# Sample values of the second differential group made inside the first group's attention

## The chip, the cores and the metric

One core of a Trainium2 chip runs the whole program. The metric is the device time of one execution in microseconds; lower is better. TensorE (PE in the profile) multiplies matrices and writes PSUM, which has eight banks; VectorE (DVE) and ScalarE (ACT) read PSUM and work elementwise; GpSimd (POOL) does small elementwise work; SyncE (SP) issues most transfers. Each engine takes its instructions in the order in which they were written and waits on semaphores for the others.

## The reference

Two layers of a diffusion backbone over 1024 sample tokens and 128 prompt tokens of width 1024. In each layer four mixers read the same normalised input. The one that matters here is differential attention, with four heads, each with two score maps:

```python
def diff_blocks(q, k, v, lam):
    def blk(qb):
        s = jnp.einsum('bqhsd,bkhsd->bhsqk', qb, k).astype(jnp.float32) * scale
        p = jax.nn.softmax(s, axis=-1)
        a = (p[:, :, 0] - lam * p[:, :, 1]).astype(v.dtype)
        return jnp.einsum('bhqk,bkhd->bqhd', a, v)
...
z = h @ lp['w_in']      # d_v, the values of this mixer, are 256 of its columns
```

The keys and values are 128 cached tokens and the 1024 sample tokens; the prompt tokens attend to themselves.

## The kernel before

A layer is a sequence of stages: filters, Hyena convolution, and then three attentions, `mla`, `gqa` and the differential one. The differential attention runs as two groups, `diff0` and `diff1`, of two heads each, since the scratch space holds the queries and keys of two heads only. For each group there is a projection stage (queries, keys, half a gate) and then `diff_attention(grp)`, of which every engine has its own version: TensorE's from line 1084, ScalarE's from line 1554, VectorE's from line 2147. A barrier ends each stage but the last.

The values of all four heads lie in one area, `VV`, a row of 256 columns for each of ten key tiles: the first 128 columns for `diff0`, the other 128 for `diff1`. The prompt tile's values come from `prompt_values`, the cached ones by a transfer. The eight sample tiles' values are computed inside the attention itself: `sample_values(grp, half, first)` (line 851) computes two tiles, 128 columns each, into PSUM bank 7, and is called in steps 0 to 3 of the group's attention by `VALUE_FILL` (line 148). After two calls the bank holds four tiles; `keep_samples(half)` (line 1598) copies these to `VV` on ScalarE, half 0 in step 1 and half 1 in step 3.

Attention runs in steps `g`. A unit is one head of one query tile of 128 queries; there are 18 units in a group, and a block is the two units of a tile. In step `g` the engines do

- the two score maps of unit `g`, each of 128 x 1152 in three banks, with two sets of banks in turn (TensorE, `scores`; map `x` waits for the exponential of map `x - 2`),
- for each map the maximum (VectorE, `maxima`) and the exponential with its sum (ScalarE, `exps`),
- for the unit before, the mix of the two maps (VectorE, `mix`, with a factor from GpSimd),
- for units `g - 2` and `g - 3`, the transposes of nine tiles in three pieces (TensorE, `turn`, into banks 6 and 7) and the copies to SBUF (ScalarE, `take`),
- in every second step, for a block `n`, the value products (TensorE, `values(n)`, bank 7, columns 0 to 127, in step 2n + 4), and their read-out (VectorE, `read_out(n)`, behind the maxima and the mix of the step).

Bank 7 is thus used by pieces of transposes, by the value products, by the fills and by `head_squares`; `take_bank(7, ...)` makes TensorE wait until its last content has been read. After the last units, steps 18 to 20 of `diff0` also run the first three projections of `diff1`.

Of the transfers, `LAST_JOB` (line 55) says which job of TensorE must be done before a weight slot is overwritten: the second half of the output weights takes the slot that holds the weights of `diff_vg`, from which the values and the differential gate are computed.

TensorE's order in a step, as written:

```python
if g < len(units): scores(g, 0)
if g % 2: turn(g - 3, 1)
if g < len(units): scores(g, 1)
if g in VALUE_FILL: ...
turn(g - 3, 2)
if g % 2: turn(g - 2, 1)
turn(g - 2, 0)
for n in due(grp, g): values(n)
```

Of the kernel before, what the change touches and what calls it, by code (L numbers as in the profile page):

```python
# [37 lines left out]
P = 128  # L38
D = 1024
KD = D // P  # L40
DEPTH = 2
NT = 8
# [4 lines left out]
GW = 256  # L47
# [7 lines left out]
SLOT = {c: n % 2 for n, c in enumerate(STREAM)}  # L55
# [2 lines left out]
            ("hy0", 0): ("u", 3, 2), ("hy1", 0): ("gate", "hy", NT),  # L58
            ("mla", 0): ("proj", "mla", NT), ("mla_gate", 0): ("gate", "mla", 1, 2),
            ("gqa", 0): ("proj", "gqa", NT), ("gqa_gate", 0): ("gate", "gqa", 1, 2),  # L60
            ("diff", 0): ("proj", "diff1", NT), ("diff_vg", 0): ("v", "diff1", 1)}
PARTS = ((0, 512), (512, 512), (1024, 128))
TWO_PI = 2.0 * math.pi

# [40 lines left out]
VV = KA + 4 * NKEY * P  # L105
# [42 lines left out]
VALUE_FILL = {0: (0, 0), 1: (0, 2), 2: (1, 0), 3: (1, 2)}  # L148
# [200 lines left out]
def program(nc, I, outs, known=None):  # L349
    with ExitStack() as ctx:  # L350
        ctx.enter_context(nc.allow_non_contiguous_dma(reason="a few short parameter columns"))
        S = Signals(nc, ctx, known)
        K = Banks(S, known)
# [27 lines left out]
        def at(off, *shape, parts=P, base=0):  # L381

            v = R[base:base + parts, off:off + int(np.prod(shape))]
            if len(shape) == 1:
                return v
            g = "abcd"[:len(shape)]
            return v.rearrange(f"p ({' '.join(g)}) -> p {' '.join(g)}", **dict(zip(g, shape)))
# [18 lines left out]
        bank = [psum[:, 512 * i:512 * (i + 1)] for i in range(8)]  # L406
# [4 lines left out]
        hT = at(HT, KD, TOK)  # L411
        oT = at(OT, KD, TOK)
        W = at(W0, 2, KD, WC)
# [245 lines left out]
        def _(pe):  # L659
# [31 lines left out]
            for l in S.layers():  # L691
# [25 lines left out]
                for o in (1, 0):  # L717
                    for t in FILTER_ORDER:
                        ps = claim(("f3", o, t), K.next())
# [341 lines left out]
                def out_product(t, half):  # L1061
# [19 lines left out]
                            last = mm(ps[:, :], o_low[t % 3][:, k, :], wh, False, k == KD - 1)  # L1081
                    last.then_inc(*K.done(("y", t, half)))

                def diff_attention(grp):


                    units, steps = UNITS[grp], tail_step(grp)
                    released = {}

                    def take_bank(b, after):  # L1090

                        if b in released:
                            pe.wait_ge(*released[b])
                        released[b] = after

                    def scores(u, s):

                        n, i, _ = units[u]
                        t, x = BLOCKS[grp][n][0][0], 2 * u + s
                        if x >= 2:  # L1100
                            pe.wait_ge(*S.at("exps", (grp, x - 2)))
                        for j, (c, w) in enumerate(chunks(t)):
                            last = mm(bank[3 * (x % 2) + j][:, 0:w], q_parts[0:96, 2 * i + s, t * P:(t + 1) * P],
                                      k_parts[0:96, 2 * i + s, c:c + w])
                        last.then_inc(*S.up("scores", (grp, x)))

                    def turn(u, j):

                        if not (0 <= u < len(units) and j < pieces(grp, u)):
                            return  # L1110
                        number, b = piece_number(grp, u, j), turn_bank(grp, u, j)
                        pe.wait_ge(*S.at("mixed", (grp, u)))
                        kts = key_tiles(grp, units[u][0])[4 * j:4 * j + 4]
                        take_bank(b, S.at("turned_scalar", (grp, number)))
                        for a in range(len(kts)):
                            last = flip(bank[b][:, a * P:(a + 1) * P], at(PROB[grp] + (u % 4) * 1152 + (4 * j + a) * P, P))
                        last.then_inc(*S.up("turned", (grp, number)))

                    def values(n):

                        kts = key_tiles(grp, n)
                        take_bank(7, S.at("read_out", (grp, n)))
                        if n == 0:
                            pe.wait_ge(*K.emptied(("v", "diff", NT)))
                            pe.wait_ge(*K.emptied(("v", grp, 1)))
                        pe.wait_ge(*S.at("turned_scalar", (grp, piece_number(grp, 2 * n + 1, pieces(grp, 2 * n + 1) - 1))))
                        for kt in kts:
                            for i in range(2):
                                prob = at(SLOTS[grp], 4, TT, P)[:, slot(grp, 2 * n + i), kts.index(kt), :]
                                for w in range(2):  # L1130
                                    row0, vc = 64 * i + 32 * w, P * int(grp[4]) + 64 * i + 32 * w
                                    last = mm(bank[7][row0:row0 + 32, 0:P], at(VV + kt * GW + vc, 32), prob,
                                              kt == kts[0], kt == kts[-1])
                        last.then_inc(*S.up("values", (grp, n)))

                    def head_squares(b):

                        n0, n1 = HEADS_NORMED[b]
                        pe.wait_ge(*S.at("head_squares", (grp, b)))
                        take_bank(7, S.at("roots_begun", (grp, b)))  # L1140
                        mm(bank[7][:, 0:(n1 - n0) * P], halves[:, :], at(DQ, (n1 - n0) * P), True, False)
                        for k in range(n1 - n0):
                            last = mm(bank[7][:, k * P:(k + 1) * P], at(TH["diff"] + k * P, P), ident[:, :],
                                      False, k == n1 - n0 - 1)
                        last.then_inc(*S.up("squares_summed", (grp, b)))

                    for w in K.settled():
                        pe.wait_ge(*w)
                    for g in range(steps):
                        if g < len(units):  # L1150
                            scores(g, 0)
                        if g % 2:
                            turn(g - 3, 1)
                        if g < len(units):
                            scores(g, 1)
                        if g in VALUE_FILL:
                            half, first = VALUE_FILL[g]
                            if first == 0:
                                take_bank(7, K.emptied(("v", grp, half)))
                            sample_values(grp, half, first)  # L1160
                        for b in normed(g - 1):
                            head_squares(b)
                        turn(g - 3, 2)
                        if g % 2:
                            turn(g - 2, 1)
                        turn(g - 2, 0)
                        for n in due(grp, g):
                            values(n)
                        if grp == "diff0" and g == len(units):
                            pe.wait_ge(*S.at("exps", (grp, 2 * g - 2)))  # L1170
                            pe.wait_ge(*S.at("exps", (grp, 2 * g - 1)))
                        if grp == "diff0" and len(units) <= g < len(units) + 3:
                            diff_project("diff1", g - len(units), [g - len(units)])
                        if grp == "diff1" and g in OUT_AHEAD:
                            out_product(*OUT_AHEAD[g])
# [125 lines left out]
        def _(act):  # L1301
# [23 lines left out]
            for l in S.layers():  # L1325
# [228 lines left out]
                def diff_attention(grp):  # L1554
# [51 lines left out]
                    for g in range(tail_step(grp)):  # L1606
                        take(g - 3, 0)
                        take(g - 3, 1)
                        if g % 2 == 0:
                            take(g - 3, 2)  # L1610
                        if g < len(units):
                            exps(g, 0)
                        if g == 3:
                            keep_samples(1)
                        for b in normed(g - 1):
                            head_roots(b)
                        if g % 2:
                            take(g - 3, 2)
                        if g < len(units):
                            exps(g, 1)  # L1620
                        if g == 1:
                            keep_samples(0)
                        if grp == "diff1" and 20 <= g < 24:
                            round_weights((g - 20) // 2, g % 2)
                        if grp == "diff1" and g == 22:
                            round_output(3)
                        if grp == "diff1" and g in OUT_AHEAD:
                            out_square(*OUT_AHEAD[g])
# [7 lines left out]
                for i in range(TT + 3):  # L1636
# [24 lines left out]
                    if 1 <= i <= TT + 1:  # L1661
                        t = i - 1
# [97 lines left out]
        def _(v):  # L1760
# [49 lines left out]
            for l in S.layers():  # L1810
# [336 lines left out]
                def diff_attention(grp):  # L2147
# [20 lines left out]
                    def read_out(n):  # L2168

                        v.wait_ge(*S.at("values", (grp, n)))  # L2170
                        nc.vector.tensor_copy(at(DD + n % 4 * P, P), bank[7][:, 0:P]).then_inc(*S.up("read_out", (grp, n)))

                    def head_norm(b):

# [424 lines left out]
```

## Time and profile before

| | us |
|---|---|
| median of three runs | 2402.87 |
| lowest and highest run | 2402.76, 2410.17 |
| profiled execution, its own time | 2401.12 |
| its span, first to last instruction | 2399.3 |
| TensorE busy in the span | 2247.4 |
| VectorE busy | 1291.8 |
| ScalarE busy | 942.4 |

The `diff0` attention of layer 0 runs from about 854 to 958 us of the span, that of `diff1` begins at about 1004; in layer 1 the copies of the fills stand at 2051.3 and 2061.8 (`diff0`) and at 2199.6 and 2210.2 (`diff1`), in the same pattern. In the trace all matmuls stand on line 666 (`mm`) and all transposes on line 670 (`flip`), the helpers that issue them; they are told apart by their shapes. One call of `mm` with two float32 operands shows as two instructions. The value products of a block are the 72 instructions of form 128*32, a fill of two tiles is 32 instructions of form 128*128 with 128 columns, a score map is three of form 96*128 with 384 columns. PE durations overlap: matmuls are pipelined and their ends are modelled.

### The profile page before, as it was taken

The numbers are of one execution on the slowest core, as the hardware profiler recorded it, in microseconds if no ns is written. First come the engines' busy times: TensorE is split into PE (matmuls) and PEld (weight loads), VectorE is DVE, ScalarE is ACT, GpSimd is POOL, SyncE is SP. The second block draws the span as 40 slices with busy tenths as digits, with TensorE's granted clock in tenths as the row PEclk, the third lists the DMA queues.
The fourth block names the chain that finished last, engine by engine and source line by source line (L and its number), as shares of the span: only waits on it lengthen the run. The fifth ranks groups of instructions, "written<-read, shape, count | busy, mean of one in ns | idle before, by whom it ended". The sixth has DMA issues, their size and how long they took to land. (4 is left out here: it accounts for less than half of the span.)

```text
span 2399.3 us, 36442 instructions
## 1 busy us (share of the span) xinstructions
PE 2247.4 (94%) x14536; PEld 1589.9 (66%) x14536; DVE 1291.8 (54%) x2418; ACT 942.4 (39%) x1939; POOL 307.1 (13%) x458
## 2 busy tenths in 40 slices
PE   6999999899999998989999999999999999889898
PEld 4656765685567776864866576657854777768657
DVE  3642764554656465583546247545645654855732
ACT  2422113553255265483224221135521652744721
POOL 0410001000100013022324000010011000220323
PEclk9999999999999999999999999999999999999999
DMA  7600100100020000113275001000001100002022
GB/s 241 243 36 29 57 18 1 55 2 15 13 67 2 4 5 7 37 37 133 79 254 224 29 1 57 19 32 24 2 15 38 42 2 6 4 7 72 2 88 88
DMA packets 75039, 124.93 MB, mean 52 GB/s; under 512 B 25778, under 2 KB 38962, under 8 KB 73332
## 3 DMA queue, kind: packets, MB, share of 16 engines
q1 hardware_dynamic: 73816, 121.64, 14.7%
q8 instruction: 117, 1.92, 0.3%
q10 hardware_dynamic: 1056, 0.96, 0.2%
q14 instruction: 50, 0.41, 0.1%
HBM read 105.38 MB, written 17.20 MB: 51 GB/s over the span
## 5 line engine op out<-in xcount | busy, mean ns | idle before, releaser
L666 PE MATMUL psum<-arena 128*32 128x128 f32 (+9 forms) x9392 | 1480.0, 388 | 57.4 <-issue 13.6
L666 PEld LDWEIGHTS psum<-arena 128*32 128x32 f32 (+3 forms) x9392 | 922.2, 150 | 540.3 <-issue 410.1
L670 PE MATMUL psum<-ident,arena 128*128 128x128 f32 (+1 forms) x2248 | 333.6, 278 | 67.3 <-ACT arena L1586 30.2
L1767 DVE TENSOR_TENSOR arena<-arena 128x32 f32<-128x32 f32 (+10 forms) x686 | 307.5, 494 | 111.2 <-ACT arena L1462 42.6
L670 PEld LDWEIGHTS psum<-ident,arena 128*128 128x128 f32 (+1 forms) x2248 | 252.2, 140 | 153.9 <-issue 103.4
L666 PE MATMUL psum<-k_parts,q_parts 96*128 96x384 f32 (+2 forms) x1000 | 268.9, 364 | 15.9 <-ACT arena L1497 4.7
L2061 DVE TENSOR_REDUCE st<-psum 128x1 f32<-128x1152 f32 (+1 forms) x144 | 177.9, 1237 | 55.2 <-PE psum L666 54.9
L2156 DVE TENSOR_REDUCE st<-psum 128x1 f32<-128x1152 f32 (+1 forms) x144 | 174.6, 1236 | 51.6 <-PE psum L666 51.3
L666 PEld LDWEIGHTS psum<-k_parts,q_parts 96*128 96x128 f32 (+1 forms) x1000 | 169.3, 192 | 34.2 <-issue 16.9
L1497 ACT ACTIVATE arena<-psum,st 128x1152 f32<-128x1152 f32 (+1 forms) x144 | 162.4, 1128 | 53.8 <-DVE st L2061 46.3
L1767 DVE TENSOR_TENSOR arena<-psum,arena 128x512 f32<-128x512 f32 (+2 forms) x104 | 57.2, 564 | 231.6 <-PE psum L666 231.6
L1512 ACT COPY arena<-psum 128x512 f32<-128x512 f32 (+1 forms) x244 | 102.0, 432 | 186.2 <-PE psum L670 186.1
L1572 ACT ACTIVATE arena<-psum,st 128x1152 f32<-128x1152 f32 (+1 forms) x144 | 162.3, 1128 | 27.6 <-DVE st L2156 26.7
L2369 POOL TENSOR_TENSOR arena<-arena 128x512 f32<-128x512 f32 (+4 forms) x74 | 135.8, 1845 | 191.9 <-ACT arena L1332 82.3
L2369 POOL TENSOR_TENSOR st<-st,minus 128x1 f32<-128x1 f32 x72 | 42.6, 592 | 738.6 <-ACT arena L1572 738.6
L2075 DVE COPY arena<-psum 128x512 f32<-128x512 f32 (+1 forms) x156 | 93.7, 612 | 28.6 <-PE psum L670 28.6
L1586 ACT COPY arena<-psum 128x512 f32<-128x512 f32 (+1 forms) x200 | 90.2, 469 | 41.7 <-PE psum L670 40.7
L2166 DVE SCALAR_TENSOR_TENSOR arena<-arena,st 128x1152 f32<-128x1152 f32 (+1 forms) x72 | 96.0, 1334 | 11.7 <-POOL st L2369 11.7
L1928 DVE SCALAR_TENSOR_TENSOR arena<-arena,hcw 128x1024 f32<-128x1024 f32 x24 | 30.8, 1285 | 124.2 <-ACT arena L1416 123.8
L1535 ACT ACTIVATE arena<-psum 128x512 f32<-128x512 f32 x36 | 21.5, 598 | 172.0 <-PE psum L666 172.0
L2369 POOL TENSOR_TENSOR st<-st,mhalf 128x1 f32<-128x1 f32 (+2 forms) x72 | 56.2, 780 | 240.4 <-DVE st L1772 240.3
L1696 ACT CAST q_parts<-psum 96x512 fp32r<-96x512 f32 (+1 forms) x54 | 31.7, 588 | 117.0 <-PE psum L670 116.5
(149 smaller groups left out, 1707.3 us busy)
## 6 DMA issues: line engine op xcount, KB each, us to landing
arena<-in_ada_w SPq DMA_DIRECT2D x12, 2048.0 KB, 8.7
arena<-in_w_in SPq DMA_DIRECT2D x10, 2048.0 KB, 8.3
arena<-in_x SPq DMA_DIRECT2D x18, 512.0 KB, 5.6
out_xs<-arena SPq DMA_DIRECT2D x18, 512.0 KB, 2.6
arena<-out_xs SPq DMA_DIRECT2D x18, 512.0 KB, 5.7
arena<-in_w_out SPq DMA_DIRECT2D x4, 2048.0 KB, 7.9
spectrum_kept<-arena SPq DMA_DIRECT2D x2, 2304.0 KB, 8.4
arena<-spectrum_kept SPq DMA_DIRECT2D x2, 2304.0 KB, 8.6
```

Of the source, the lines that this page charges most:

```text
L666: return nc.tensor.matmul(out, lhsT, rhs, start=start, stop=stop)
L670: return nc.tensor.transpose(out, src, ident[0:n, 0:n])
L1497: nc.scalar.activation(at(buf, nk, w), psum[:, 512 * b0:512 * (b0 + nk)].rearrange("p (c n) -> p c n", c=nk)[:, :, 0:w], ACT.Exp, bias=st[ ...
L1512: nc.scalar.copy(at(SLOTS[grp] + slot(grp, u) * 1152 + 512 * j, nk * P), bank[b][:, 0:nk * P]).then_inc(*S.up("turned_scalar", (grp, number)))
L1572: nc.scalar.activation(at(buf, nk, w), psum[:, 512 * b0:512 * (b0 + nk)].rearrange("p (c n) -> p c n", c=nk)[:, :, 0:w], ACT.Exp, bias=st[ ...
L1586: nc.scalar.copy(at(SLOTS[grp] + slot(grp, u) * 1152 + 512 * j, nk * P), bank[b][:, 0:nk * P]).then_inc(*S.up("turned_scalar", (grp, number)))
L1767: return nc.vector.tensor_tensor(out, a, b, op)
L2061: nc.vector.tensor_reduce(st[:, 16 + x % 4:17 + x % 4], psum[:, 512 * b0:512 * (b0 + nk)].rearrange("p (c n) -> p c n", c=nk)[:, :, 0:w], ...
L2075: nc.vector.tensor_copy(at(SLOTS[grp] + slot(grp, u) * 1152 + 512 * j, nk * P), bank[b][:, 0:nk * P]).then_inc(*S.up("turned_vector", (grp ...
L2156: nc.vector.tensor_reduce(st[:, 16 + x % 4:17 + x % 4], psum[:, 512 * b0:512 * (b0 + nk)].rearrange("p (c n) -> p c n", c=nk)[:, :, 0:w], ...
L2166: nc.vector.scalar_tensor_tensor(p0, p1, c, p0, ALU.mult, ALU.add).then_inc(*S.up("mixed", (grp, u)))
L2369: return nc.gpsimd.tensor_tensor(out, a, b, op)
```

## The change

The sample values of `diff1` are computed during the attention of `diff0`. After `values(n)` for n from 0 to 7 a new function `next_values(n)` computes tile n's 128 columns for `diff1` (eight calls of `mm`) into columns 128 to 255 of bank 7. VectorE's `read_out(n)` waits for both, copies the value products as before, and then copies the new values to `VV`. The next user of bank 7 waits for this second copy. In `diff1` the fills in steps 0 to 3 and the two copies on ScalarE are gone. `diff0` keeps its own. The slot of `diff_vg` counts as free after the last gate product of `diff1`.

```diff
--- before.py
+++ after.py
@@ -58,7 +58,7 @@
             ("hy0", 0): ("u", 3, 2), ("hy1", 0): ("gate", "hy", NT),
             ("mla", 0): ("proj", "mla", NT), ("mla_gate", 0): ("gate", "mla", 1, 2),
             ("gqa", 0): ("proj", "gqa", NT), ("gqa_gate", 0): ("gate", "gqa", 1, 2),
-            ("diff", 0): ("proj", "diff1", NT), ("diff_vg", 0): ("v", "diff1", 1)}
+            ("diff", 0): ("proj", "diff1", NT), ("diff_vg", 0): ("gate", "diff", 1, 2)}
 PARTS = ((0, 512), (512, 512), (1024, 128))
 TWO_PI = 2.0 * math.pi
 
@@ -1081,6 +1081,14 @@
                             last = mm(ps[:, :], o_low[t % 3][:, k, :], wh, False, k == KD - 1)
                     last.then_inc(*K.done(("y", t, half)))
 
+                def next_values(t):
+
+                    ps = claim(("v", "diff1", t), [7])
+                    for k in range(KD):
+                        last = mm(ps[:, P:2 * P], hT[:, k, t * P:(t + 1) * P], W[:, SLOT["diff_vg", 0], k, P:2 * P],
+                                  k == 0, k == KD - 1)
+                    last.then_inc(*K.done(("v", "diff1", t)))
+
                 def diff_attention(grp):
 
 
@@ -1122,7 +1130,7 @@
                         take_bank(7, S.at("read_out", (grp, n)))
                         if n == 0:
                             pe.wait_ge(*K.emptied(("v", "diff", NT)))
-                            pe.wait_ge(*K.emptied(("v", grp, 1)))
+                            pe.wait_ge(*K.emptied(("v", grp, 1 if grp == "diff0" else NT - 1)))
                         pe.wait_ge(*S.at("turned_scalar", (grp, piece_number(grp, 2 * n + 1, pieces(grp, 2 * n + 1) - 1))))
                         for kt in kts:
                             for i in range(2):
@@ -1153,7 +1161,7 @@
                             turn(g - 3, 1)
                         if g < len(units):
                             scores(g, 1)
-                        if g in VALUE_FILL:
+                        if grp == "diff0" and g in VALUE_FILL:
                             half, first = VALUE_FILL[g]
                             if first == 0:
                                 take_bank(7, K.emptied(("v", grp, half)))
@@ -1166,6 +1174,9 @@
                         turn(g - 2, 0)
                         for n in due(grp, g):
                             values(n)
+                            if grp == "diff0" and n < NT:
+                                next_values(n)
+                                released[7] = K.emptied(("v", "diff1", n))
                         if grp == "diff0" and g == len(units):
                             pe.wait_ge(*S.at("exps", (grp, 2 * g - 2)))
                             pe.wait_ge(*S.at("exps", (grp, 2 * g - 1)))
@@ -1610,7 +1621,7 @@
                             take(g - 3, 2)
                         if g < len(units):
                             exps(g, 0)
-                        if g == 3:
+                        if grp == "diff0" and g == 3:
                             keep_samples(1)
                         for b in normed(g - 1):
                             head_roots(b)
@@ -1618,7 +1629,7 @@
                             take(g - 3, 2)
                         if g < len(units):
                             exps(g, 1)
-                        if g == 1:
+                        if grp == "diff0" and g == 1:
                             keep_samples(0)
                         if grp == "diff1" and 20 <= g < 24:
                             round_weights((g - 20) // 2, g % 2)
@@ -2168,7 +2179,13 @@
                     def read_out(n):
 
                         v.wait_ge(*S.at("values", (grp, n)))
+                        ahead = grp == "diff0" and n < NT
+                        if ahead:
+                            v.wait_ge(*K.full(("v", "diff1", n)))
                         nc.vector.tensor_copy(at(DD + n % 4 * P, P), bank[7][:, 0:P]).then_inc(*S.up("read_out", (grp, n)))
+                        if ahead:
+                            nc.vector.tensor_copy(at(VV + n * GW + P, P), bank[7][:, P:2 * P]
+                                                  ).then_inc(*K.drained(("v", "diff1", n)))
 
                     def head_norm(b):
 
```

## Rows read from the trace of the kernel before

**Rows 1.** The page's busy times: us, share of the span, instructions.

```profile
PE 2247.4 (94%) x14536; PEld 1589.9 (66%) x14536; DVE 1291.8 (54%) x2418; ACT 942.4 (39%) x1939; POOL 307.1 (13%) x458
```

**Rows 2.** Table of stretches, busy us by engine: steady diff0 block, diff1 opening step.

```profile
884.70:893.43 8.73, 7.38 (x103) 5.69 (x103) 8.19 (x8) 7.55 (x15) 1.84 (x6) 1.00 0.01 3
...
1008.90:1013.55 4.65, 4.65 (x40) 4.65 (x39) 3.78 (x3) 2.60 (x5) 0.95 (x3) 1.00 0.00 0
```

**Rows 3.** Timeline, steady diff0 block: start, us, instruction, idle before it, releaser.

```profile
894.55 0.47 PEld L666 LDWEIGHTS psum<-k_parts,q_parts 96*128 96x128 f32 x3 [0.29 <-ACT arena L1572]
...
896.16 2.17 PE L666 MATMUL psum<-arena 128*32 128x128 f32 x72
...
898.26 0.79 PE L666 MATMUL psum<-k_parts,q_parts 96*128 96x384 f32 x3
...
898.48 0.28 DVE L2171 COPY arena<-psum 128x128 f32<-128x128 f32 x1
...
899.09 2.72 DVE L2156 TENSOR_REDUCE st<-psum 128x1 f32<-128x1152 f32 x2 [0.33 <-PE psum L666]
...
900.54 1.22 ACT L1572 ACTIVATE arena<-psum,st 128x1152 f32<-128x1152 f32 x1
...
901.91 1.23 ACT L1572 ACTIVATE arena<-psum,st 128x1152 f32<-128x1152 f32 x1
...
903.27 0.47 PEld L666 LDWEIGHTS psum<-k_parts,q_parts 96*128 96x128 f32 x3 [0.28 <-ACT arena L1572]
```

**Rows 4.** Timeline around the opening of diff1: gate products, a fill, second copy.

```profile
1001.09 1.95 PE L666 MATMUL psum<-arena 128*128 128x128 f32 x16
...
1005.46 3.73 PE L666 MATMUL psum<-arena 128*128 128x128 f32 x32
...
1024.45 0.58 ACT L1602 COPY arena<-psum 128x512 f32<-128x512 f32 x1 [2.26 <-PE psum L666]
```

**Rows 5.** Timeline, opening of diff1: maxima, exponentials, scores, mix, first copy.

```profile
1005.14 2.62 DVE L2156 TENSOR_REDUCE st<-psum 128x1 f32<-128x1152 f32 x2 [1.30 <-PE psum L666]
...
1006.54 1.22 ACT L1572 ACTIVATE arena<-psum,st 128x1152 f32<-128x1152 f32 x1 [1.14 <-DVE st L2156]
...
1008.95 1.31 PE L666 MATMUL psum<-k_parts,q_parts 96*128 96x384 f32 x6
...
1012.31 1.41 DVE L2166 SCALAR_TENSOR_TENSOR arena<-arena,st 128x1152 f32<-128x1152 f32 x1
...
1018.95 0.58 ACT L1586 COPY arena<-psum 128x512 f32<-128x512 f32 x1 [0.51 <-PE psum L670]
...
1020.88 1.22 ACT L1572 ACTIVATE arena<-psum,st 128x1152 f32<-128x1152 f32 x1
...
1027.12 2.62 DVE L2156 TENSOR_REDUCE st<-psum 128x1 f32<-128x1152 f32 x2 [3.56 <-PE psum L666]
```

**Rows 6.** Timeline, later diff0 blocks: fifth, seventh and eighth.

```profile
917.34 0.79 PE L666 MATMUL psum<-k_parts,q_parts 96*128 96x384 f32 x3
...
918.42 2.61 DVE L2156 TENSOR_REDUCE st<-psum 128x1 f32<-128x1152 f32 x2
...
932.94 3.81 PE L666 MATMUL psum<-arena 128*32 128x128 f32 x72
...
940.95 5.82 PE L666 MATMUL psum<-arena 128*32 128x128 f32 x88
```

**Rows 7.** Table of stretches: granted clock (PEclk, third number from the end).

```profile
427.50:431.50 4.00, 1.67 (x12) 1.14 (x11) 3.64 (x14) 1.35 (x4) 0.00 (x0) 1.00 0.42 83
...
431.50:434.50 3.00, 3.00 (x7) 1.79 (x6) 0.69 (x1) 0.40 (x2) 0.29 (x1) 0.50 1.03 395
...
932.90:936.80 3.90, 3.90 (x75) 3.46 (x73) 0.99 (x1) 0.79 (x3) 1.39 (x3) 0.56 0.01 2
```

## The prediction

> **What bounds the kernel now.** I read the page's shares first: TensorE is busy 94% of the span, VectorE 54% [rows 1]. That is an average over stages, so it doesn't say what a TensorE microsecond costs in the two stretches which this change touches, and I went there by the table of stretches. In a steady block of the first differential group (one query tile, two units, four score maps) TensorE is busy 7.38 of 8.73 us and VectorE 8.19 [rows 2]; in the opening of the second group, where its sample values are made today, TensorE is busy in all of the 4.65 us of one step while VectorE works 3.78 [rows 2]. So the opening is TensorE's, and in the steady block it has 1.35 us of idle time. By shares alone the move looks right. The timeline of one steady block says otherwise, and there the reader should follow who waits for whom [rows 3]:
>
> - 894.55: TensorE starts the second score map of unit g, released by ScalarE's exponential (L1572);
> - behind it on TensorE stand two transposes and then the value products, 72 instructions in 2.17 us from 896.16;
> - 898.26: right behind them, the first score map of the next unit;
> - 899.09: VectorE's maximum of that map, after 0.33 us of idle time that TensorE ended; two maxima take 2.72 us;
> - 900.54 and 901.91: the two exponentials, each 0.1 us after its maximum;
> - 903.27: the next block's second score map, released by the second exponential, 8.72 us after 894.55.
>
> This loop closes on itself and holds the value products. Its waits are all hand-overs (0.29, 0.33, 0.28 us), none is slack. VectorE is busy in nearly all of the block and yet waits for TensorE at the one place that counts.
>
> **The change, part by part.** *Added, in the first group.* After each of eight blocks' value products come 8 calls, which the trace shows as 16 instructions of 128 columns. A fill of two tiles is 32 such instructions in 3.73 us, and such sixteen alone took 1.95 [rows 4]. Chained behind other work I take half a fill: 3.73 / 2 = 1.87 us. They stand between 896.16's products and 898.26's scores, inside the loop. Everything behind them on TensorE's queue moves by 1.87: the scores at 898.26, so the maximum at 899.09, so the exponential at 900.54. TensorE's later wait for ScalarE's copy inside the odd step would shrink, but the branch through VectorE is no shorter, so this returns nothing. Cost 1.87 us a block.
>
> Three blocks are not like this one [rows 6]. In the fifth, VectorE starts its maxima at 918.42 with no idle time, 1.08 us after the scores' start where the others need 0.83: 0.25 us of slack there. In the seventh the products take 3.81 us at the lower clock, and TensorE is what all wait for. In the eighth TensorE runs 5.82 us in one piece, products and next group's projection. Both pay in full. Sum for the first group: 8 x 1.87 - 0.25 = 14.7 us a layer.
>
> *The read-out.* VectorE now waits for the eight new products too, with the next maxima behind it on its queue, and then makes a second copy of 128x128, 0.28 us like the first [rows 3]. It is hidden: the maxima behind it need scores that start where the new products end and take 0.83 us to arrive (898.26 to 899.09), and two copies take 0.56. If that cover of 0.27 us were gone, each block would pay up to the 0.28 us of the second copy, 2.2 us a layer; below nothing it can't go, as it only adds work. Bank 7's next user on TensorE, a transpose, stands behind two more score maps, later than both copies. The new claim of the bank waits for a drain one block old: nothing.
>
> *Removed, in the second group's opening.* Four fills of 3.73 us go, and the two copies of 0.58 us on ScalarE with the 2.26 us that it sat waiting for the second [rows 4]. What is late next? VectorE. It starts at 1005.14 and reaches unit 4 at 1027.12 [rows 5]. Before that stand four pairs of maxima (2.62 us) and three mixes (1.41): 4 x 2.62 + 3 x 1.41 = 14.71, which is a floor at 1019.85; the saving can't pass 7.3 us. To the floor I add the waits that stay. Unit 1's first score map needs the first exponential (1006.54 + 1.22, a hand-over of 0.13 as at 903.27, and 0.83 to arrive: 1008.72), 0.96 us after VectorE is free. Unit 3's second map stands on TensorE behind a transpose that needs ScalarE's copy of the one before: unit 2's second exponential ends at 1016.7 in this schedule, the copy (0.58) at 1017.4, the map starts at 1017.9 behind the transpose and arrives at 1018.7, where VectorE was free at 1018.05: 0.65. Unit 4's first map, behind two more transposes, comes 0.25 late. That gives 1019.85 + 1.86 = 1021.7, a saving of 5.4 us. On ScalarE nothing in this is longer than before, where from that first copy to unit 3's exponential it took 1018.95 to 1020.88 with the transpose in between.
>
> All this holds at the full clock, 2.4 GHz. The fills are also what keeps TensorE working in the opening: without them it would do 1.31 us of scores [rows 5] in each step of 2.62 + 1.41 = 4.0 us. In one place TensorE had been busy 1.67 of 4.00 us, and then the granted clock stood at 0.50, that is 1.2 GHz [rows 7]; in another the 72 products took 3.81 in place of 2.17 us at such a clock [rows 6, 7], a factor of 1.76. With that factor on the opening's scores (0.79 to 1.39 a map) and transposes, three maps lie on the path, and the hand schedule reaches unit 4 at 1023.6: the saving is 3.5 us. If one more steady piece runs at the lower clock it gives back another 3.81 - 2.17 = 1.6: 1.9 us. So the saving lies between 1.9 and 5.4; I take 3.5, as the opening without fills is nearest to the stretch of rows 7.
> The Trainium skill ("TensorE: Matmul & The Clock Gate", section "HAM oscillation — how this bites in real kernels") states that waits between short bursts of matmuls bring the throttled clock back. By that rule the opening runs at 1.2 GHz and the net is the one below; without it the net would be 18.6 us. The trace agrees so far as rows 7 go; no run here shows an opening without fills.
>
> *Moved and waits.* The second half of the output weights is now loaded after the second group's gate products, not after its fills, some 20 us sooner (those products end at 1003.0, the last fill at 1024.4 [rows 4]), and is needed 18 units later: nothing. The second group's first value products wait for the last of the new copies, long done: nothing. No other DMA is moved past anything.
>
> **The sum.** Per layer 14.7 - 3.5 = 11.2 us; two layers 22.4. Against the profiled execution's 2401.12 us (span 2399.3): 2423.5. The median of the runs is 2402.87, 1.75 higher: 2425.3, and I say 2425.
>
> **The rivals.**
> *Hidden, so faster.* If VectorE, at 8.19 of 8.73 us, sets the block's pace, the new products fit beneath it. Wholly hidden they cost nothing and the openings give 2 x 5.4: 2402.9 - 10.8 = 2392. It decides from the point at which VectorE has 1.87 us of its own work left when the scores arrive. For it speak VectorE's share and TensorE's idle 1.35 us; against it the 0.33 us of idle time before 899.09: there VectorE has no work left already. Half of this: TensorE's own work becomes the bound, 7.38 + 1.87 = 9.25 against 8.73, 0.52 us a block, 8 x 0.52 - 5.4 = -1.2 a layer, 2400.5. That would need its hand-over waits to vanish.
> *The clock stays up.* Saving 5.4, net 9.3 a layer: 2402.9 + 18.6 = 2421.5. For it: no row shows this opening without fills, and its level is open. Against it: rows 7.
> *Dearer.* The copy's cover fails (2.2 a layer) and the lower clock reaches into the steady blocks (saving 1.9): 14.7 + 2.2 - 1.9 = 15.0, two layers 30: 2433.
> *It doesn't shorten the opening.* If ScalarE's chain of copies and exponentials holds unit 4 back as the fills did, the saving is near 1: 27 us, 2430. Rows 5 speak against it: VectorE's waits there were ended by TensorE, the last of them, before unit 4, after 3.56 us.
>
> **How the numbers follow.** Forecast 2422 to 2428: 0.45. Clock up: 0.20. Dearer, and opening not shortened: 0.20 together. Half hidden: 0.09. Hidden: 0.06. The range leaves out the last two and holds the bounds of the clock: a place where it falls or no longer falls (the seventh block has one such in layer 0) is worth 1.6 us either way: 2414 to 2434. A measurement of this kernel can tell 0.3%, 7.2 us, from no change; so slower by more is 0.86, within 0.09, faster 0.05.
>
> **What would show it.** In the changed kernel's steady block: sixteen instructions behind the 72, and the distance from one block's products to the next 10.6 us in place of 8.7 (a distance of 9.3 or less says hidden); VectorE's idle time before the first maximum grown, both copies inside it. In the opening: unit 4's first maximum 16 to 19 us after the first, not 22, and a granted clock below 1.00 there. Wrong if the blocks keep 8.7 us, or if the clock never falls and the opening gains more than 7 us.

## The result and the profile after

The changed kernel takes 2426.18 us (median of six runs, 2423.03 to 2427.64) against 2403.67 us for the kernel before (six runs, 2400.82 to 2410.17). The ratio is 1.0089, with a 95% interval of 1.0078 to 1.010: slower by 22.5 us. The forecast was 2425. The profiled execution took 2425.03 us with a span of 2423.2, which is 23.9 us more than the span of before.

The page's busy times of the changed kernel:

```profile
PE 2261.3 (93%) x14536; PEld 1599.4 (66%) x14536; DVE 1294.9 (53%) x2434; ACT 939.8 (39%) x1935; POOL 307.0 (13%) x458
```

Against [rows 1] the number of TensorE's instructions is the same, VectorE has 16 more (two layers of eight copies) and ScalarE four fewer. The same TensorE work stands at another place, and it takes 23.9 us more. Where they went shows in the steady block of the first group. Timeline of the changed kernel (start, us, instruction, idle time before it and its releaser), which answers to [rows 3]:

```profile
887.67 0.47 PEld L666 LDWEIGHTS psum<-k_parts,q_parts 96*128 96x128 f32 x3 [0.28 <-ACT arena L1583]
...
889.28 4.15 PE L666 MATMUL psum<-arena 128*32 128x128 f32 x88
...
891.39 1.86 PEld L666 LDWEIGHTS psum<-arena 128*128 128x128 f32 x16 [0.20 <-issue]
...
893.20 0.77 PE L666 MATMUL psum<-k_parts,q_parts 96*128 96x384 f32 x3
893.55 0.29 DVE L2185 COPY arena<-psum 128x128 f32<-128x128 f32 x1 [1.85 <-PE psum L666]
...
893.75 0.28 DVE L2187 COPY arena<-psum 128x128 f32<-128x128 f32 x1
...
894.01 2.62 DVE L2167 TENSOR_REDUCE st<-psum 128x1 f32<-128x1152 f32 x2
...
895.46 1.22 ACT L1583 ACTIVATE arena<-psum,st 128x1152 f32<-128x1152 f32 x1 [0.43 <-DVE st L2167]
...
900.26 5.27 PE L666 MATMUL psum<-arena 128*32 128x128 f32 x88
```

The 72 value products have become 88 instructions. The weights of the sixteen new ones start at 891.39, those of the score map behind them at 893.17, so they hold TensorE's queue for 1.78 us. VectorE meanwhile stands idle for 1.85 us, ended by TensorE; before, its copy showed no idle time ahead of it. From one block's value products to the next it is now 10.52 us (889.28 less 878.77, the products one block earlier, is 10.51), where it was 8.73 [rows 2]. The block after 889.28 is longer still, 10.98 us, and the products at its end (900.26) take 5.27 instead of 4.15: there the granted clock was low. Table of stretches of the changed kernel (stretch, length, busy us of PE, PEld, DVE, ACT and POOL, then granted clock, DMA share and GB/s): a steady stretch, three stretches in the first group, and the openings of the second group in both layers:

```profile
885.00:893.00 8.00, 6.59 (x104) 5.46 (x103) 6.38 (x5) 6.90 (x13) 1.84 (x6) 1.00 0.01 3
...
899.10:902.60 3.50, 3.35 (x48) 2.90 (x52) 3.11 (x3) 3.15 (x6) 0.42 (x2) 0.51 0.02 5
943.50:947.00 3.50, 3.24 (x38) 2.38 (x42) 1.71 (x2) 2.35 (x8) 2.07 (x6) 0.51 0.03 7
...
1022.00:1039.10 17.10, 13.15 (x41) 10.18 (x42) 13.46 (x11) 12.18 (x21) 3.62 (x12) 0.50 0.20 75
2131.00:2135.00 4.00, 4.00 (x42) 3.19 (x44) 3.69 (x4) 3.42 (x8) 0.93 (x3) 0.57 0.00 0
2220.00:2237.20 17.20, 12.80 (x40) 9.81 (x41) 13.57 (x12) 12.21 (x21) 3.35 (x10) 0.50 0.23 86
```

Both openings now run some 17 us at half rate (1.2 GHz). Whole openings of layer 0, from the first maximum of the second group to that of unit 4, before and after (two kernels, same table):

```profile
1005.14:1027.12 21.98, 20.98 (x170) 20.03 (x168) 14.56 (x11) 13.23 (x23) 2.85 (x10) 1.00 0.06 17
```

```profile
1020.31:1038.51 18.20, 13.06 (x42) 9.75 (x41) 14.56 (x12) 12.21 (x22) 3.18 (x10) 0.55 0.28 106
```

TensorE issues 128 instructions fewer, and the opening is only 3.78 us shorter. Its timeline says why it isn't more:

```profile
1020.31 2.62 DVE L2167 TENSOR_REDUCE st<-psum 128x1 f32<-128x1152 f32 x2 [1.31 <-PE psum L666]
...
1023.07 2.59 PE L666 MATMUL psum<-k_parts,q_parts 96*128 96x384 f32 x6 [2.26 <-ACT arena L1583]
...
1024.43 2.62 DVE L2167 TENSOR_REDUCE st<-psum 128x1 f32<-128x1152 f32 x2 [1.50 <-PE psum L666]
...
1035.05 2.46 PE L670 MATMUL psum<-ident,arena 128*128 128x128 f32 x9
...
1035.29 1.36 DVE L2167 TENSOR_REDUCE st<-psum 128x1 f32<-128x1152 f32 x1 [1.25 <-PE psum L666]
...
1038.51 2.62 DVE L2167 TENSOR_REDUCE st<-psum 128x1 f32<-128x1152 f32 x2 [0.54 <-PE psum L666]
```

TensorE waits 2.26 us for an exponential at 1023.07, and the pair of score maps behind that wait takes 2.59 us, where it took 1.31 [rows 5]. VectorE, which should now set the pace, still waits for TensorE: 1.50, 1.25 and 0.54 us, at the three places where the prediction's schedule for the full clock had 0.96, 0.65 and 0.25.

To account for the span I took the first maximum of each group as the mark. Of before in layer 0 the first group's stands at 855.23 and the second's is in [rows 5]; of layer 1:

```profile
2042.58 2.62 DVE L2156 TENSOR_REDUCE st<-psum 128x1 f32<-128x1152 f32 x2 [0.69 <-PE psum L666]
...
2190.85 2.62 DVE L2156 TENSOR_REDUCE st<-psum 128x1 f32<-128x1152 f32 x2 [1.29 <-PE psum L666]
```

In the changed kernel, beside 1020.31 above:

```profile
855.32 2.62 DVE L2167 TENSOR_REDUCE st<-psum 128x1 f32<-128x1152 f32 x2 [0.72 <-PE psum L666]
...
2055.28 2.62 DVE L2167 TENSOR_REDUCE st<-psum 128x1 f32<-128x1152 f32 x2 [0.73 <-PE psum L666]
...
2218.77 2.62 DVE L2167 TENSOR_REDUCE st<-psum 128x1 f32<-128x1152 f32 x2 [1.29 <-PE psum L666]
```

| us | layer 0 | layer 1 |
|---|---|---|
| first maximum of the first group to that of the second, before | 149.91 | 148.27 |
| the same, after | 164.99 | 163.49 |
| difference | +15.08 | +15.22 |
| first maximum of the second group to its last read-out, before | 104.70 | 106.35 |
| the same, after | 102.53 | 102.34 |
| difference | -2.17 | -4.01 |

Together +24.1; all else, the start among it, is -0.2. In layer 0 the second group gives back 1.6 of its 3.8 us near its end, where a block falls to the lower clock that didn't before; in layer 1 both kernels have such a place.

### The profile page after: what moved, and what is told of

Its sections match the earlier page's. It is cut to its first block and busy times, and to the rows that moved or that the text cites. A ratio compares the mean times of both kernels' runs of the same rounds, so it can differ in the third digit from the quotient of the medians.

```text
span 2423.2 us, 36464 instructions
## 1 busy us (share of the span) xinstructions
PE 2261.3 (93%) x14536; PEld 1599.4 (66%) x14536; DVE 1294.9 (53%) x2434; ACT 939.8 (39%) x1935; POOL 307.0 (13%) x458
## 5 line engine op out<-in xcount | busy, mean ns | idle before, releaser
L666 PE MATMUL psum<-arena 128*32 128x256 f32 (+9 forms) x9392 | 1486.7, 390 | 57.5 <-issue 13.6
L670 PEld LDWEIGHTS psum<-ident,arena 128*128 128x128 f32 (+1 forms) x2248 | 257.3, 142 | 150.4 <-issue 96.9
L666 PE MATMUL psum<-k_parts,q_parts 96*128 96x384 f32 (+2 forms) x1000 | 275.9, 372 | 26.2 <-ACT arena L1583 10.7
```

The source lines that it names most:

```text
L666: return nc.tensor.matmul(out, lhsT, rhs, start=start, stop=stop)
L670: return nc.tensor.transpose(out, src, ident[0:n, 0:n])
```

## The experiments

The theory: the sixteen instructions lengthen a loop that TensorE, VectorE and ScalarE close together, so the first group pays their whole time, and the opening gives back less than it could, since the clock falls in it. Rivals: the read-out (its wait and second copy) is what the blocks pay for, and the clock has no part in the opening.

**The two halves apart: the added work alone.** The new products are made and `diff1`'s own fills stay, so the values are computed twice (`ahead` is a job name of its own). In parts, against the changed kernel:

```diff
-                    ps = claim(("v", "diff1", t), [7])
+                    ps = claim(("ahead", t), [7])
...
-                        if grp == "diff0" and g in VALUE_FILL:
+                        if g in VALUE_FILL:
...
-                        if grp == "diff0" and g == 3:
+                        if g == 3:
                             keep_samples(1)
```

> The second group's values are made twice: ahead, in the first group's attention, as in the changed kernel, and again by the fills in the second group's opening, as before. So only the added part acts. Theory (the loop): each block of the first group is 10.5 us in place of 8.7, the opening of the second group stays at 22.0 us from first maximum to unit 4's, and with 15.1 us a layer the time is 2403.7 + 30 = 2434 us (2430 to 2438). Rival (the opening never paid, and the whole net of 22.5 us is the added part): 2426 us.

Measured: 2433.86 us against 2404.96, ratio 1.012 (1.0103 to 1.0138), +28.9 us. Timeline, value products of three blocks in a row:

```profile
889.54 4.15 PE L666 MATMUL psum<-arena 128*32 128x128 f32 x88
...
900.06 4.15 PE L666 MATMUL psum<-arena 128*32 128x128 f32 x88
...
910.58 4.15 PE L666 MATMUL psum<-arena 128*32 128x128 f32 x88
```

Blocks of 10.52 us, at the full clock. The first group's stage in layer 0 runs from 855.55 to 1017.88, 162.33 us, with no place at the lower clock; against 148.27 the price is 14.06 us. The opening is the old one (table of stretches):

```profile
1017.88:1039.86 21.98, 20.97 (x170) 20.03 (x168) 14.55 (x11) 13.19 (x23) 2.87 (x10) 1.00 0.06 18
```

**The removal alone.** The kernel before without `diff1`'s fills and copies:

```diff
-                        if g in VALUE_FILL:
+                        if grp == "diff0" and g in VALUE_FILL:
...
-                        if g == 3:
+                        if grp == "diff0" and g == 3:
                             keep_samples(1)
```

> The kernel before without the fills of the second group; the sample values of that group are left out. So only the removed part acts. Theory (saving at the lower clock): unit 4's first maximum 18.2 us after the first in place of 22.0, granted clock near 0.5 in the opening, first group's blocks 8.7 us; 2 x 3.8 saved: 2396 us (2393 to 2400, as a clock drop moves in or out). Rival (full clock, VectorE's floor): 16.6 us, 2393 us. Rival (no saving of its own): 2404 us.

Measured: 2398.03 us, ratio 0.9966 (0.9953 to 0.9979), -6.9 us. With the run above, +28.9 - 6.9 = +22.0: the two halves add up to the change's 22.5. Opening of layer 0 (table of stretches):

```profile
1007.01:1025.20 18.19, 13.05 (x42) 9.74 (x41) 14.55 (x11) 12.21 (x22) 3.19 (x10) 0.55 0.28 105
```

This is the opening of the changed kernel to 0.01 us, with blocks of 8.73 us before it: what the first group does has no part in it. In layer 1 of the same execution the same opening is shorter, and there the clock was back at the full rate before its end:

```profile
2190.36:2207.93 17.57, 12.34 (x41) 8.72 (x39) 14.66 (x11) 11.65 (x20) 2.82 (x9) 0.61 0.29 111
```

The work is the same in both layers, and the layer with the higher mean clock (0.61 against 0.55) is 0.62 us shorter.

**Filling the opening again, with less.** If the clock costs what the prediction says, an opening with *more* work must be shorter. Each of the opening's steps 0 to 2 makes one tile's values, eight calls, and ScalarE copies the three tiles once after step 2; the other five tiles are left out:

```diff
+                        if grp == "diff1" and g < 3:
+                            if g == 0:
+                                take_bank(7, K.emptied(("v", grp, 1)))
+                                claim(("v", grp, 1), [7])
+                            for k in range(KD):
+                                last = mm(bank[7][:, g * P:(g + 1) * P], hT[:, k, g * P:(g + 1) * P],
+                                          W[:, SLOT["diff_vg", 0], k, P:2 * P], k == 0, k == KD - 1)
...
-                        if g in VALUE_FILL:
+                        if grp == "diff0" and g in VALUE_FILL:
```

> The kernel before, where the second group's opening makes one tile of values in each of steps 0, 1 and 2 (8 calls each, copied by ScalarE after step 2), none in step 3; the values of the other five tiles are left out. Theory (the clock costs the rest of the saving): TensorE's clock stays at 1.00, and although 24 calls are back the opening is shorter than without any: 16.6 us to unit 4's first maximum, 2393 us. Rival (the clock doesn't matter there, only TensorE's amount of work): 18.2 us or more, 2396 to 2399 us.

Measured: 2388.53 us, ratio 0.993 (0.9918 to 0.9943). Opening (table of stretches, then the timeline around the new products):

```profile
1003.97:1020.41 16.44, 12.79 (x89) 10.86 (x87) 14.39 (x11) 12.16 (x22) 2.82 (x9) 1.00 0.31 109
```

```profile
1004.31 1.95 PE L666 MATMUL psum<-arena 128*128 128x128 f32 x16
...
1007.56 2.63 DVE L2170 TENSOR_REDUCE st<-psum 128x1 f32<-128x1152 f32 x2 [0.96 <-PE psum L666]
...
1011.43 2.61 DVE L2170 TENSOR_REDUCE st<-psum 128x1 f32<-128x1152 f32 x2
```

With 47 more matmul instructions in its records than the opening without fills has (89 against 42), it is 1.75 us shorter (16.44 against 18.19), and the clock stays at 1.00. The third pair of maxima starts with no idle time, so VectorE sets the pace there, and 16.44 is close to the 16.6 of the prediction's schedule for the full clock (1021.7 less 1005.14), 1.73 above its floor of 14.71. That the clock has no part in the opening falls with this. The gain was larger than expected: 16.4 us by the medians, 12.6 by the profiled spans (2399.3 less 2386.7), of which the two openings give 11.1. The two figures differ because the profiled execution of before (2401.12) was 3.8 us below this median. Of the 1.5 us left in the spans, a stage that this run doesn't touch can give all: from the first maximum of `mla` in layer 1 to that of `gqa` it took 236.08 us before, with the lower clock for some 10 us from 1626, and 234.24 in this run, without it.

**Read-out or products?** The changed kernel with one of the eight calls, so the wait and the second copy stay and 7/8 of each product are left out:

```diff
-                    for k in range(KD):
-                        last = mm(ps[:, P:2 * P], hT[:, k, t * P:(t + 1) * P], W[:, SLOT["diff_vg", 0], k, P:2 * P],
-                                  k == 0, k == KD - 1)
+                    last = mm(ps[:, P:2 * P], hT[:, 0, t * P:(t + 1) * P], W[:, SLOT["diff_vg", 0], 0, P:2 * P])
```

> The changed kernel with one of the eight calls in each block; seven eighths of the second group's sample values are left out. VectorE's added wait, its second copy and the release of bank 7 behind it all stay. Theory (the loop holds the products): 2 of 16 instructions left, 0.25 us a block, blocks of 9.0 us, the opening as in the changed kernel: 2403.7 + 2 x (8 x 0.25 - 3.8) = 2400 us. Rival (the wait and the copy on VectorE make the cost): blocks stay above 10 us, 2420 us or more.

Measured: 2402.25 us, ratio 0.9986 (0.9977 to 0.9996). Timeline of a block:

```profile
891.66 2.59 PE L666 MATMUL psum<-arena 128*32 128x128 f32 x74
...
894.35 0.29 DVE L2183 COPY arena<-psum 128x128 f32<-128x128 f32 x1 [0.29 <-PE psum L666]
...
894.56 0.28 DVE L2185 COPY arena<-psum 128x128 f32<-128x128 f32 x1
...
894.81 2.62 DVE L2165 TENSOR_REDUCE st<-psum 128x1 f32<-128x1152 f32 x2
...
900.61 2.59 PE L666 MATMUL psum<-arena 128*32 128x128 f32 x74
```

The block is 8.95 us, 0.22 above 8.73. An eighth of 1.79 is 0.22, so the wait and the copy cost nothing that shows, and the kernel as a whole is no slower than before (2402.25 against 2404.96 us). The products are the price.

**Twice the products**, as the same question from the other side (each call made twice; the second pass overwrites the first with the same values):

```diff
-                    for k in range(KD):
+                    for k in 2 * list(range(KD)):
```

> The changed kernel with the eight calls of each block made twice (the second pass overwrites the first with the same values). Theory (the loop has no slack for TensorE): each block grows by another 1.79 us, from 10.5 to 12.3, and the time by 2 x 8 x 1.79 = 28.6: 2455 us. Rival (the first 1.79 us were dear because of the new wait and the second copy, the next ones are not): less than 1 us a block, under 2442 us.

A single execution took 2455.42 us, 29 above the changed kernel. Value products of two blocks in a row:

```profile
884.52 5.94 PE L666 MATMUL psum<-arena 128*32 128x128 f32 x104
...
896.83 5.94 PE L666 MATMUL psum<-arena 128*32 128x128 f32 x104
```

12.31 us a block, again 1.79 above 10.52. No part of either sixteen is hidden.

**How much cover the copy has.** The second copy in four parts of 32 columns:

```diff
-                            nc.vector.tensor_copy(at(VV + n * GW + P, P), bank[7][:, P:2 * P]
-                                                  ).then_inc(*K.drained(("v", "diff1", n)))
+                            for c in range(P, 2 * P, 32):
+                                last = nc.vector.tensor_copy(at(VV + n * GW + c, 32), bank[7][:, c:c + 32])
+                            last.then_inc(*K.drained(("v", "diff1", n)))
```

> The changed kernel with VectorE's second copy split into four of 32 columns each, so that VectorE is longer between the new products' end and its next maximum; nothing else. Theory (the copies lie in the time that the scores take to arrive, with next to nothing to spare: they end within 0.1 us of the scores' arrival in the changed kernel): the longer copies show in full, some 0.4 us a block, blocks of 10.9 us, 2426 + 2 x 8 x 0.4 = 2433 us. Rival (cover to spare): blocks stay at 10.5 us, 2426 us.

A single execution took 2434.63 us. Timeline of a block's read-out:

```profile
899.41 0.29 DVE L2185 COPY arena<-psum 128x128 f32<-128x128 f32 x1 [1.86 <-PE psum L666]
899.61 0.47 DVE L2188 COPY arena<-psum 128x32 f32<-128x32 f32 x4
...
900.01 2.61 DVE L2167 TENSOR_REDUCE st<-psum 128x1 f32<-128x1152 f32 x2
```

From the first copy to the maxima it is 0.60 us where it was 0.46 (894.01 less 893.55), and the block grows by the same 0.14, to 10.66. So no cover is left behind the second copy. The total was near what was expected, but not for this reason: 16 x 0.14 is 2.2 us, and the other 6 of the 8.4 above the changed kernel's median are not from the copies. Each of its two first-group stages holds two places at the lower clock, four in all against the changed kernel's three. The spans differ by 9.6 us (2432.8 less 2423.2): 3.2 of it in the first groups, the copies and that place, and 6.4 elsewhere, 3.8 of this already ahead of the first attention stage of layer 0 (its first maximum at 448.04 against 444.27), which the copies don't touch.

**Three tiles back.** The changed kernel, with tiles 0 to 2 made in the opening as in the three-tile run, and tiles 3 to 7 ahead, behind the value products:

```diff
-                            if grp == "diff0" and n < NT:
+                            if grp == "diff0" and 3 <= n < NT:
                                 next_values(n)
```

> The changed kernel with three of the eight tiles given back to the second group's opening, one in each of steps 0, 1 and 2; only five blocks of the first group carry products ahead. All values are computed. Theory: five blocks of 10.5 us, the others 8.7; the opening keeps its clock and reaches unit 4 in 16.4 us; against the kernel before 2 x (5 x 1.79 - 5.5) = +6.9 us: 2412 us (2408 to 2416). Rival (the prices don't add: the opening's saving came from the missing work alone): opening of 18.2 us or more, 2415 us and above.

Measured: 2414.63 us against 2406.12, ratio 1.0033 (1.002 to 1.0046). Value products in a row, then the opening (table of stretches):

```profile
891.32 2.17 PE L666 MATMUL psum<-arena 128*32 128x128 f32 x72
...
900.06 2.17 PE L666 MATMUL psum<-arena 128*32 128x128 f32 x72
...
908.79 4.15 PE L666 MATMUL psum<-arena 128*32 128x128 f32 x88
```

```profile
1019.17:1035.60 16.43, 12.78 (x89) 10.86 (x87) 14.38 (x11) 12.16 (x22) 2.82 (x9) 1.00 0.30 108
```

Blocks without new products keep 8.73 us, and the opening is the short one. Against the kernel before the loss is 8.5 us in place of 22.5, but five tiles at 1.79 us, 8.95, still cost more than the 5.5 that the opening gives. Twice the difference is 6.9; in the profiled execution the first groups also hold four places at the lower clock, against one before.

**Another place for the last two tiles.** What is left to ask is whether some tiles can go somewhere else than this loop. In the kernel before, `diff1`'s tile 7 goes to the end of `diff0`'s stage, ahead of the barrier, and tile 6 to the end of `diff1`'s projection, with a copy of one tile each on ScalarE; tiles 0 to 5 stay in steps 0 to 2 of the opening:

```diff
-                        if g in VALUE_FILL:
+                        if g in VALUE_FILL and (grp == "diff0" or g < 3):
...
+                    if grp == "diff1":
+                        project("diff1", "v", 6, "diff_vg", P, P, K.next())
...
+                    if grp == "diff0":
+                        project("diff1", "v", 7, "diff_vg", P, P, [3])
                     if grp != "diff1":
                         stage_end(pe)
```

> The kernel before with only the second group's last fill (step 3, two tiles) moved: one tile to the end of the first group's stage, where TensorE waits 1.3 us for the barrier, one to the end of the second group's projection, where it waits 1.1 us for ScalarE. Six tiles stay in steps 0 to 2. All values are computed. Theory: the opening reaches unit 4 in 19.4 us in place of 22.0 at the full clock; the moved tiles cost 1.8 less the waits, 0.5 and 0.75; net -1.3 us a layer, 2402 us against 2404.9, at the edge of what can be told from no change. Rival (they cost their full 1.8 us each): +1 us a layer, 2407 us.

Measured: 2401.73 us against 2406.12, ratio 0.9979 (0.997 to 0.9988): about 4 us faster than the kernel before, and so than both. Opening (table of stretches):

```profile
1011.39:1029.92 18.53, 17.34 (x137) 16.25 (x135) 14.56 (x12) 12.84 (x23) 2.80 (x9) 1.00 0.22 74
```

The opening is 3.45 us shorter, at the full clock. The stage ahead of it (860.73 to 1011.39) is 150.66 us against 148.27: the two moved tiles cost 2.39, more than the 1.25 that was expected of them. That is a net gain of 1.06 us a layer by the trace, 2.1 in all; the medians differ by 4.4, and what makes up the difference these runs don't show. The spans of the two profiled executions say the reverse (2401.5 against 2399.3), but this run's is 3.7 us behind already at the first attention stage (its first maximum at 447.97 against 444.23), where the two kernels are the same. So the gain rests on the medians and on the lengths of the two stages, and its size is open.

## Why the forecast held, and where its steps did not

*The loop* held. The block was to grow from 8.73 to 10.6 us and is 10.52; the products cost their whole time, as one call, eight and sixteen show (0.22, 1.79, 3.58 us a block). The term was a little over-sized: half a fill, 1.87 us, stood for 1.79. The fifth block's slack of 0.25 us was real: the two spacings about it grew by 3.27 together, 0.31 less than two times 1.79. The clean price is 14.06 us a layer where the sum had 14.7.

*The opening* held in its mechanism, and its size was 3.8 us where 3.5 was taken (unit 4's first maximum comes 18.20 us after the first one; the hand schedule at 1.2 GHz gave 18.5). The run without fills and the run with three tiles together show what the clock does there: granted 0.55 and 18.19 us with less work, 1.00 and 16.44 us with more. The Trainium skill ("TensorE: Matmul & The Clock Gate", section "HAM oscillation — how this bites in real kernels") says, of bursts of matmuls that are shorter than the waits between them, that these waits bring the throttled clock back. The trace agrees that a wait does it: in the changed kernel the clock falls inside TensorE's wait of 2.26 us before 1023.07 (granted 1.00 from 1021 to 1022, 0.53 from 1022 to 1023). But it then stayed low with waits that were shorter than the bursts, 2.26 and 1.53 us before pairs of score maps of 2.59 us each. The rival "the clock stays up" needed the opening at full rate and falls.

*The cover of the read-out* missed. The prediction gave the second copy 0.27 us to spare, as it let the copies begin when the scores begin. But VectorE has a hand-over of its own: the first copy starts 0.35 us behind the scores (893.55 after 893.20), and copies and maxima then stand back to back, the maxima at 894.01, 0.81 us behind the scores where they were 0.83 before. So the second copy was free, but with nothing to spare that the trace can resolve, and the longer, split copy was paid in full. The rival "dearer" falls by its price: the copy cost nothing. Its other half, the lower clock in steady blocks, came in part.

*The clock term* was put in one place only, the opening. In the first group the stretched blocks have three low-clock places, two in layer 0 and one in layer 1, where before there was one (1.6 us). The stages stand 2.66 and 1.16 us above the clean 162.33; against 1.64 and 0 before that is +2.2 us, which no term of the sum held, only the 1.6 us either way in the range. That the longer blocks bring these places is not shown: the run with the added work alone has the same blocks, with none in layer 0 and two in layer 1. In the spans they are most of what closes the sum: by the measured terms at a steady clock, 2 x (14.06 - 3.8) = 20.5 us, +2.2 for these places, +1.6 for the block in layer 0's second group and a remainder of -0.4 give the 23.9 of the spans. The forecast of 22.4 came near in part by luck: terms that were too dear by 0.6 us (the products) and 0.3 us (the opening's saving) a layer, 1.9 in all, stood in for clock places that weren't counted.

*Hidden, or half hidden* falls by the block: 9.3 us or less was its mark, and 1.85 us of VectorE's idle time now stands ahead of the copies. *The opening isn't shortened* falls with 18.20 against 21.98.

*The moved load* of the output weights now runs in the opening (DMA share 0.28 where it was 0.06). No cost of it shows: the sum closes without a term for it, and the opening with three tiles is the shortest at a share of 0.31.

## What to carry to other kernels

Idle time of an engine in a stretch is room for more work only if nobody waits for what stands behind that work on its queue. Here TensorE had 1.35 us idle in a block, and even two extra instructions were paid in full, because the loop through VectorE and ScalarE closed over them. And when work is taken out of a stretch, look at what clock the rest will get: a part of it left in as cover (three tiles of eight) can be better than none.

## What the runs showed of the chip that was not expected

- Sixteen more instructions in each of three steps made the opening 1.75 us *shorter*, as the granted clock stayed at 1.00 in place of 0.55. The prediction had the lower clock as likely, and 16.6 us at the full clock; that a part of the removed work, put back, would restore the full clock was not in it. In the run with the removal alone the same work takes 18.19 us at a mean clock of 0.55 in one layer and 17.57 at 0.61 in the other.
- The price of a tile's values depends on where it stands. In the loop it is 1.79 us each. In the opening the first three are free and more than free, the next three cost 2.09 together (18.53 less 16.44), and the last two 3.45 (21.98 less 18.53), by openings whose fills are also spread differently over the steps. Behind the last attention unit and the last projection two cost 2.39.
- The lower clock also came up in stretches where TensorE was busy nearly throughout: 3.35 of 3.50 us at 899.10, at 0.51. Busy time there is time at half rate. Such places appear in some blocks and not in others (two in layer 0, one in layer 1; none and two in the run with the added work alone, by one execution each); what decides between them stays open.
